# A decoder step's tail: three tiles of the last expert's rows placed ahead of the returned rows, and one gate unit's low half on GpSimd

## The diff under test

Three things are moved. (1) In the last expert step VectorE copies its half of the result ahead of one unit's low half, and ScalarE instead of VectorE copies the spilled rows' result. SyncE waits for the scatters itself, where GpSimd passed the signal on. (2) The low half of gate unit `N_GATE` goes from VectorE to GpSimd, behind a wait for VectorE's one-hots (`lists_in`). `last_product` and `last_add` of tiles 1 and 2 go ahead of `head`; a semaphore `row_add` counts the additions. The load of the final gain is issued later. (3) In the final norm the sigmoids of the last columns come earlier on ScalarE, gated columns earlier on VectorE, and the third tile's left scaling goes from ScalarE to VectorE.

```diff
+LAST_ADD = [1, 2, 3, 7, 9]
+PAIR_ADD = [4, 5, 6, 8, 10]
...
 # SyncE
-            sp.wait_ge(pairs_full, 1)
+            sp.wait_ge(scattered, 16 * (STEPS - 1))
+            sp.wait_ge(spill_out, 32)
             for half_of, signal in ((slice(0, C), head_in), (slice(C, D), pair_in[0])):
                 sp.dma_start(...)
             for t in range(1, TILES):
-                if t >= 2:
-                    sp.wait_ge(*low_done(N_GATE + t - 2))
+                sp.wait_ge(*low_done(N_GATE + t - 2))
...
-                sp.wait_ge(y_left, i + 1)
+                sp.wait_ge(y_left, i + 1 if i < VECTOR_LEFT else i)
...
 # GpSimd
-            g.wait_ge(spill_dve, SP_RES)
+            g.wait_ge(spill_act, SP_RES)
             nc.gpsimd.indirect_dma_start(pairs..., spill_res, ...).then_inc(spill_out, 16)
+            g.wait_ge(lists_in, 3)
+            split_low(N_GATE)
...
-            g.wait_ge(scattered, 16 * (STEPS - 1))
-            g.wait_ge(spill_out, 32)
-            nc.gpsimd.memset(token[:, 1:2], 0.0).then_inc(pairs_full, 1)
             split_low(N_GATE + 2)
...
 # ScalarE, last_step
                 hidden_high(e0)
                 result(step_unit(e0, 5), e0 - 1)
+                act.wait_ge(spill_pe, SP_DOWN)
+                copy(spill_res, bank[2][:, 0:2 * P]).then_inc(spill_act, 1)
...
 # ScalarE, the end
             normed_high(2, GATE)
+            load_final_gain()
...
             right_square(7)
+            gate_sigmoid(9)
             left_norm(1)
-            gate_sigmoid(9)
+            gate_sigmoid(10)
             right_square(8)
-            left_norm(2)
-            gate_sigmoid(10)
             right_square(9)
...
 # VectorE, last_step
                 split_low(N_GATE - 2)
+                result(step_unit(e0, 5), e0 - 1)
+                hidden_low(e0)
                 split_low(N_GATE - 1)
-                hidden_low(e0)
-                result(step_unit(e0, 5), e0 - 1)
-                v.wait_ge(spill_pe, SP_DOWN)
-                nc.vector.tensor_copy(spill_res, bank[2][:, 0:2 * P]).then_inc(spill_dve, 1)
...
             last_rows()
-            split_low(N_GATE)
             split_low(N_GATE + 1)
...
             def combine(t):
-                last_add(t)
+                if t > 2:
+                    last_add(t)
                 v.wait_ge(pair_in[t], 16)
+                v.wait_ge(row_add, LAST_ADD[t])
...
+            def left_scale(i):
+                t = FINISH[i]
+                at = H[0:rows(t), t, 0:C]
+                v.wait_ge(norm_done, 3 * TILES + t + 1)
+                v.wait_ge(final_root, i + 1)
+                link(nc.vector.tensor_scalar(at, at, rs[0:rows(t), FINAL, t:t + 1], None, ALU.mult))
...
-            last_add(0)
+            for t in range(3):
+                last_add(t)
+            v.wait_ge(row_add, LAST_ADD[2])
             v.wait_ge(gain_in, 48)
             head(...)
...
+            gated(7)
             right_norm(0)
-            gated(7)
+            gated(8)
             right_norm(1)
-            gated(8)
-            right_norm(2)
             gated(9)
             gated(10)
+            left_scale(VECTOR_LEFT)
+            right_norm(2)
             right_norm(3)
...
 # TensorE
             last_product(0)
             last_product(1)
-            keep_clock(bank[4], 18)
+            keep_clock(bank[4], 6)
+            pe.wait_ge(row_add, LAST_ADD[0])
+            last_product(2)
+            keep_clock(bank[4], 9)
+            pe.wait_ge(row_add, LAST_ADD[2])
             pe.wait_ge(head_norm, 1)
...
-            last_product(2)
             gate_part(0, 1).then_inc(s_ps, 1)
+            pe.wait_ge(row_add, LAST_ADD[1])
             gate_rows(1)
```

More of the change, by code:

```diff
@@ L97 @@
 LAST = FINISH[-1]
+VECTOR_LEFT = 2
+LAST_ADD = [1, 2, 3, 7, 9]
+PAIR_ADD = [4, 5, 6, 8, 10]
 MIX_BANKS = [0, 1, 5, 0, 1]
@@ L110 @@
 SP_LIST, SP_ROWS, SP_GATE, SP_UP, SP_INNER, SP_DOWN = range(1, 7)
-SP_ROWS_SB, SP_SILU, SP_INNER_SB = range(1, 4)
+SP_ROWS_SB, SP_SILU, SP_INNER_SB, SP_RES = range(1, 5)
 GENERAL = 6 + 1 + OVERFLOW_MAX + 6
-SP_PICKED, SP_LISTED, SP_MUL, SP_RES = range(TILES, TILES + 4)
+SP_PICKED, SP_LISTED, SP_MUL = range(TILES, TILES + 3)
 def expert_at(s):
@@ L399, in hybrid_layer @@
         head_lo = sem("head_lo")
-        pair_add = sem("pair_add")
+        row_add = sem("row_add")
         gate_root = sem("gate_root")
@@ L496, in low_done @@
                 return lo_pool, n - DVE_LOWS + 1
-            if n == N_GATE + 2:
-                return lo_pool, N_LOW - DVE_LOWS + 1
-            return lo_dve, DVE_LOWS + n - N_LOW + (1 if n < N_GATE + 2 else 0) + 6 * d
+            if n in (N_GATE, N_GATE + 2):
+                return lo_pool, N_LOW - DVE_LOWS + 1 + (n - N_GATE) // 2
+            return lo_dve, DVE_LOWS + n - N_LOW + (n < N_GATE + 2) - (n > N_GATE) + 6 * d
         def wait_used(eng, n, d=0):
@@ L634, in _ @@
                     wait_all(sp, (v_gu, j))
+                sp.wait_ge(pairs_full, 1)
             for n in range(N_GATE + 2, N_UNITS):
                 load_unit(n)
-            sp.wait_ge(pairs_full, 1)
+            sp.wait_ge(scattered, 16 * (STEPS - 1))
+            sp.wait_ge(spill_out, 32)
             for half_of, signal in ((slice(0, C), head_in), (slice(C, D), pair_in[0])):
@@ L956, in _ @@
                         overflow_gather(j + 1)
-            g.wait_ge(scattered, 16 * (STEPS - 1))
-            g.wait_ge(spill_out, 32)
-            nc.gpsimd.memset(token[:, 1:2], 0.0).then_inc(pairs_full, 1)
+                nc.gpsimd.memset(token[:, 1:2], 0.0).then_inc(pairs_full, 1)
             split_low(N_GATE + 2)
@@ L1313, in _, with load_final_gain @@
             split_high(N_GATE + 2)
-            src = a["norm_final_g"].rearrange("(o d) -> o d", o=1)
-            act.dma_start(gain_final[:, :], src.to_broadcast([P, D])).then_inc(final_gain_in, 16)
+            def load_final_gain():
+                src = a["norm_final_g"].rearrange("(o d) -> o d", o=1)
+                act.dma_start(gain_final[:, :], src.to_broadcast([P, D])).then_inc(final_gain_in, 16)
             def gate_square(t):
@@ L1320, in gate_square @@
                     act.wait_ge(head_add, 1)
-                act.wait_ge(pair_add, t + 1)
+                act.wait_ge(row_add, PAIR_ADD[t])
                 act.wait_ge(sq_done, 2 * TILES + t)
@@ L1982, in last_add @@
                 v.wait_ge(last_ps, t + 1)
-                link(nc.vector.scalar_tensor_tensor(out=H[0:r, t, :], in0=pair[t % 2][0:r, :], scalar=last_w[0:r, t:t + 1],
-                                                    in1=H[0:r, t, :], op0=ALU.mult, op1=ALU.add))
+                nc.vector.scalar_tensor_tensor(out=H[0:r, t, :], in0=pair[t % 2][0:r, :], scalar=last_w[0:r, t:t + 1],
+                                               in1=H[0:r, t, :], op0=ALU.mult, op1=ALU.add).then_inc(row_add, 1)
             def combine(t):
                 r = rows(t)
-                last_add(t)
+                if t > 2:
+                    last_add(t)
                 v.wait_ge(pair_in[t], 16)
+                v.wait_ge(row_add, LAST_ADD[t])
                 link(nc.vector.scalar_tensor_tensor(out=H[0:r, t, :], in0=pair_rows[t][0:r, 0:D], scalar=w1[0:r, t:t + 1],
@@ L1993, in combine @@
                 nc.vector.scalar_tensor_tensor(out=H[0:r, t, :], in0=pair_rows[t][0:r, D:2 * D], scalar=w2[0:r, t:t + 1],
-                                               in1=H[0:r, t, :], op0=ALU.mult, op1=ALU.add).then_inc(pair_add, 1)
+                                               in1=H[0:r, t, :], op0=ALU.mult, op1=ALU.add).then_inc(row_add, 1)
             def gained(t):
@@ L2001, in gained @@
                 v.wait_ge(gain_in, 48)
-                v.wait_ge(pair_add, t + 1)
+                v.wait_ge(row_add, PAIR_ADD[t])
                 nc.vector.tensor_tensor(two[0:r, (t % 2) * D:(t % 2 + 1) * D], H[0:r, t, :], gain[0:r, :],
@@ L2037, in right_norm, with head @@
                                                in1=gain_final[0:r, C:], op0=ALU.mult, op1=ALU.mult).then_inc(y_sb, 1)
-            def head(half_of, arrived, added, made):
+            def left_scale(i):
[4 more added lines that the diff above has]
+                link(nc.vector.tensor_scalar(at, at, rs[0:rows(t), FINAL, t:t + 1], None, ALU.mult))
+            def head(half_of, arrived, added, count, made):
                 row = two[:, half_of]
@@ L2047, in head @@
                                                in1=H[:, 0, half_of], op0=ALU.mult, op1=ALU.add).then_inc(added, 1)
-                v.wait_ge(added, 1)
+                v.wait_ge(added, count)
                 nc.vector.tensor_tensor(row, H[:, 0, half_of], gain[:, half_of], ALU.mult).then_inc(made, 1)
-            last_add(0)
+            for t in range(3):
+                last_add(t)
+            v.wait_ge(row_add, LAST_ADD[2])
             v.wait_ge(gain_in, 48)
-            head(slice(0, C), head_in, head_add, head_norm)
-            head(slice(C, D), pair_in[0], pair_add, norm_done)
```

(4 more changed lines are left out.)

## The program it belongs to

```python
h = x + mix                                            # 512 prompt rows + 64 sample rows, D = 1024
h = h + hierarchical_moe(rms_norm(h, norm_ffn_g), ...) # 16 experts, top 2 of one group, D_EXPERT = 512
gate = sigmoid(rms_norm(h, norm_ple_g) @ w_ple_gate)   # (576 x 1024) @ (1024 x 1024)
h = h + (p @ w_ple_proj) * gate
y = rms_norm(h, norm_final_g)
```

## Where the time went without the edit

| what | value |
|---|---|
| median of 3 runs | 607.9 us |
| the profiled execution's own time | 606.56 us |
| its span in the trace | 604.8 us |
| TensorE busy | 585.1 us (97%) |
| VectorE busy | 498.9 us (82%) |
| ScalarE busy | 357.4 us (59%) |
| GpSimd busy | 195.0 us (32%) |
| mean granted TensorE clock | 0.986 |

### Profiler output for the unedited kernel

How to read it: one execution, slowest core, us unless ns; L and a number is a source line. 1 busy time by engine, 2 the same in 40 slices (tenths; PEclk the granted TensorE clock), 3 DMA queues, 4 the chain that set the end, 5 groups by cost and what they waited for, 6 DMA issues and landing times.

```text
span 604.8 us, 9493 instructions
## 1 busy us (share of the span) xinstructions
PE 585.1 (97%) x3295; PEld 489.8 (81%) x3295; DVE 498.9 (82%) x560; ACT 357.4 (59%) x378; POOL 195.0 (32%) x224
## 2 busy tenths in 40 slices
PE   8999999999999899999999999999999999899994
PEld 6999978987887678888888888888888888687783
DVE  4689997997644766999999999999998986888476
ACT  6722424425535627778777777777787775632256
POOL 8063955995200020123322322321321410321124
PEclk9999999999999889999999999999999999999997
DMA  9988211026252437899999999999999986880004
GB/s 249 284 225 310 71 69 53 18 79 231 80 178 88 140 122 264 305 318 403 394 378 374 379 395 372 394 387 382 386 366 384 397 306 233 268 296 0 1 1 156
DMA packets 74920, 147.21 MB, mean 243 GB/s; under 512 B 10012, under 2 KB 21884, under 8 KB 74431
## 3 DMA queue, kind: packets, MB, share of 16 engines
q1 hardware_dynamic: 68133, 132.69, 62.0%
q0 software_dynamic: 5008, 9.55, 4.2%
q10 hardware_dynamic: 1746, 4.53, 2.3%
HBM read 140.70 MB, written 14.00 MB: 256 GB/s over the span
## 4 chain that ended last, share of the span: by engine, by line
PE 81%; DVE 9%; ACT 2%; POOL 2%; issue 2%; DMA 2%; POOLq 0%; ACTq 0%; DVEq 0%
PE pair L2105 21%; PE pair L2107 20%; PE pair L2106 20%; PE pair L2194 7%; PE pair L2129 4%; DVE pair L1523 2%; PE pair L2182 1%; PE pair L2114 1%; PE pair L2115 1%; PE pair L2509 1%; DMA raw<-pairs 1%; ACT act L997 1%; DMA pairs<-wide,conv 1%; POOL lo L698 1%; POOL two L740 1%
## 5 line engine op out<-in xcount | busy, mean ns | idle before, releaser
L1451 DVE TENSOR_TENSOR lo<-raw,hi 128x2048 fp32r<-128x2048 f32 x104 | 235.8, 2290 | 40.9 <-ACT hi L997 40.4
L997 ACT ACTIVATE hi<-raw 128x2048 fp32r<-128x2048 f32 (+1 forms) x114 | 215.0, 1902 | 51.2 <-PE pair L2107 31.3
L2105 PE MATMUL pair<-hi,act 128*128 128x512 f32 (+1 forms) x580 | 232.6, 401 | 0.8 <-issue 0.5
L2107 PE MATMUL pair<-hi,act 128*128 128x512 f32 (+1 forms) x580 | 226.2, 390 | 0.0
L2106 PE MATMUL pair<-lo,act 128*128 128x512 f32 (+1 forms) x580 | 226.0, 390 | 0.0
L2105 PEld LDWEIGHTS pair<-hi,act 128*128 128x128 f32 (+1 forms) x580 | 109.1, 188 | 29.0 <-DVE lo L1451 3.4
L2107 PEld LDWEIGHTS pair<-hi,act 128*128 128x128 f32 (+1 forms) x580 | 109.1, 188 | 23.8
L2106 PEld LDWEIGHTS pair<-lo,act 128*128 128x128 f32 (+1 forms) x580 | 109.4, 189 | 20.9
L997 ACT ACTIVATE act<-pair 128x1024 fp32r<-128x1024 f32 (+3 forms) x50 | 38.0, 773 | 67.3 <-PE pair L2129 42.3
L891 POOL DMA_INDIRECT pairs<-two,few x15 | 38.2, 2549 | 105.2 <-DVE two L1817 105.2
L1523 DVE SCALAR_TENSOR_TENSOR pair<-conv,vecs,pair 128x512 f32<-128x512 f32 x104 | 69.5, 746 | 0.0
(11 more groups left out here) (300 smaller groups left out, 597.8 us busy)
## 6 DMA issues: line engine op xcount, KB each, us to landing
raw<-in_w_exp_gate SPq DMA_DIRECT2D x32, 1024.0 KB, 11.8
raw<-in_w_exp_up SPq DMA_DIRECT2D x32, 1024.0 KB, 11.6
raw<-in_w_exp_down SPq DMA_DIRECT2D x32, 1024.0 KB, 12.6
h<-in_x_prompt SPq DMA_DIRECT2D x8, 512.0 KB, 6.4
raw<-in_w_in SPq DMA_DIRECT2D x8, 512.0 KB, 7.6
raw<-in_w_in SPq DMA_DIRECT2D x4, 1024.0 KB, 8.2
raw<-in_w_out SPq DMA_DIRECT2D x4, 1024.0 KB, 9.6
raw<-in_w_ple_gate SPq DMA_DIRECT2D x4, 1024.0 KB, 8.7
```

Of the source, the lines that this page charges most:

```text
L997: return nc.scalar.activation(out_, in_, ACT.Copy)
L1451: nc.vector.tensor_tensor(lo[:, n % SPLIT, :], raw[:, n % RAW, :], hi[:, n % SPLIT, :].bitcast(F32), ALU.subtract).then_inc(lo_dve, 1)
L2105: mm(out_, x_hi, w_hi, start=start, stop=False)
L2107: return mm(out_, x_lo, w_hi, start=False, stop=stop)
```

## Expected

VectorE was taken to set the pace up to the second row tile's low half, then TensorE, with ScalarE, VectorE and GpSimd alternating at the end; 0.2 + 2.3 + 1.0 = 3.5 us off 607.9 gave 604.4 us, range 602.8 to 606.4.

## Measured

The kernel now needs 0.65% more time.

The changed kernel took 611.45 us (median, 609.94 to 614.27) against 607.88 us for the kernel before (605.49 to 609.49): ratio 1.0065, 95% interval 1.0052 to 1.0078. It is 0.65% slower. The profiled execution took 610.64 us, with a span of 608.9 us and a mean granted clock of 0.981.

The account below looks back on a forecast made before the run.

Parts of the forecast that it names:

- Giving one split to GpSimd saves VectorE some 0.7 us: Last expert step: GpSimd does one of two gate splits; of 2.25 us only some 0.7 counts, as VectorE's other waits for ScalarE.
- Three additions of the last expert's rows, then the head 0.2 us earlier: Last expert step: three row additions of 1.28 us stand ahead of the returned rows, to about 530.5; head 0.2 us earlier.
- The additions of tiles 1 and 2, moved away, give 2.3 us behind the head: Behind the head: two additions of 1.29 us leave the chain ending at 547.53; of 2.6 us TensorE can use about 2.3.
- 1.0 us at the end from the new order of sigmoids and scalings: Last output columns: sigmoids first and one scaling moved to VectorE bring the last gated columns earlier; counted as 1.0 us.
- The way to a slower time: GpSimd's split beside VectorE's delays low halves and additions some 3 us, TensorE idle, lower clock: 610 us; slower by over 0.5%: 0.06.

## Review

### Why the prediction was wrong

The forecast was 604.4 us, 3.5 us faster; the change made the kernel 0.65% slower (611.45 against 607.88 us).

**The main cause: GpSimd's split held up VectorE's.** The split that the change gave to GpSimd (the low half of one gate unit) ran beside the split that VectorE kept, and both read two tensors from SBUF. VectorE's took 6.30 us instead of 2.29. When only GpSimd's wait was changed, so that it began behind VectorE's split, that split took 2.29 us again and the low halves of the last expert's rows ended 4.02 us sooner; the time fell to 608.8 us (ratio to before 1.0027, 1.0005 to 1.0049, against 1.0065). The Trainium skill states this in SBUF — State Buffer, section Who interferes with whom: a VectorE instruction with two SBUF inputs contends with a GpSimd instruction that reads SBUF, the later one waiting for the whole of the other. The traces agree: VectorE's split ended 2.2 us after GpSimd's first one, and GpSimd's next then took 6.62 us instead of 4.55.

**The second part followed from the first: the clock.** While it waited for these low halves TensorE was idle for 4.61 us; its granted clock fell to 0.50, the 1.2 GHz level, and the products that place the rows came late. With 17 filler products (matmuls whose results are not used) over that wait, and the split still held for 6.31 us, the clock stayed at 1.0 and the head (the adding of tile 0's returned rows) began 1.58 us sooner. In the changed kernel the head started 5.64 us later than before; 4.02 and 1.58 make 5.60 of it.

Step by step:

- *Giving one split to GpSimd saves VectorE some 0.7 us.* This is the step that failed and turned the gain into a loss. The sum counted GpSimd's split as free for VectorE, with VectorE's remaining one at 2.25 us. The low halves ended 3.09 us later than before, not 0.7 us sooner. With the hold taken away they ended 0.93 us sooner, so the saving itself was sized well.
- *Three additions of the last expert's rows, then the head 0.2 us earlier.* Nearly right without the hold: with GpSimd's split behind VectorE's the head was ready to start 0.06 us later than before, although all three additions stood ahead of it. The sum put no wait between the additions; there the third waited 0.73 us for its products. In the changed kernel the head started 5.64 us later.
- *The additions of tiles 1 and 2, moved away, give 2.3 us behind the head.* Right: from the end of the head's last low half to that of tile 1 it is 7.64 us after and 10.14 before, 2.50 less. It only repaid part of the head's delay. TensorE did carry the rest on: the 3.06 us left at that point are 3.11 at the end.
- *1.0 us at the end from the new order of sigmoids and scalings.* This term failed too: nothing of it reached the end. Reckoned from tile 1's low half, the last sigmoid began 1.39 us earlier and the last gated column ended 1.28 us earlier, but the last scaling ended only 0.52 us earlier (53.51 against 54.03). In between, GpSimd took 1.58 us instead of 0.96 from ScalarE's last square to the last tile's scale factor. VectorE was then running two scalings with two tensors in SBUF each, and GpSimd's last operation, 0.94 us instead of 0.55, ended 0.40 us after them. That looks like the same hold, the other way round; no run tried it. The time from the last scaling to the end of the span then grew from 3.29 to 3.86 us, and the rest was lost. The stores of the four prompt tiles are issued within 5.05 us instead of 6.05; whether that is why was not tried.
- *The way to a slower time.* The rival had GpSimd's split beside VectorE's, low halves some 3 us late, TensorE idle at a lower clock, 610 us, as part of a 0.06 chance. That is what happened, though the rival gave no reason for the delay. A trace of before gave a hint that it deserved more: of the head's four additions of returned rows, the one that began while GpSimd was still splitting took 0.85 us and ended 0.55 us after GpSimd's split, the others took 0.74 or 0.75.

**What is left open.** With the split put back on VectorE and the rest of the change kept, the kernel took 609.16 us, ratio 1.0034 (1.0011 to 1.0058), so the rest of the change was no gain by itself. There the head comes 3.10 us later than before, in three parts. VectorE's one-hots end 0.96 us later: it idles 1.23 and 0.48 us about the result copy that was moved ahead of a split, where it idled 0.52 us before. (In the changed kernel this did not count: there VectorE's split still idled 0.55 us for its high half.) The way from the low halves to the head is 0.98 us longer at a clock of 1.0 (5.11 against 4.13 us), and another 1.16 us longer in this kernel, where TensorE idles 2.47 us and its clock falls. The regained 2.5 us nearly cover these: the trace ends only 0.53 us later than before (94.12 against 93.59 us from a common start). The rest of that ratio is not accounted for by one trace. No run freed both of GpSimd's splits from VectorE's two-input operations; when the first waited, the second held the head instead, whose first operation took 3.38 us in place of 0.75. So whether the three early additions pay without any hold stays open.

### What to carry to other kernels

Before giving a two-input elementwise operation to GpSimd, look at what VectorE runs in that stretch: if it reads two tensors from SBUF, the two operations may take turns, as they did here, and the move then saves VectorE nothing. Place it beside operations that read PSUM, such as the three additions of the last expert's rows, which kept their 1.28 us here. And follow any engine's delay to TensorE: an idle stretch there can cost a second time, at the lower clock.

### What the runs showed of the hardware

- Exclusion in both directions between VectorE and GpSimd: VectorE's 128 x 2048 split took 6.30 us beside GpSimd's and 2.29 without; GpSimd's took 6.62 and 4.55. It holds for the scaled addition of returned rows as well (`scalar_tensor_tensor`, 128 x 512): 3.38 instead of 0.75 us with `raw` and `h` in SBUF.
- The idle time of an instruction held in this way shows as busy time: VectorE has no gap in the profile while it waits, only a long row. A row far longer than its twins is the sign to look for.
- The length of an idle stretch alone didn't tell whether the clock fell. In the kernel with 17 filler products TensorE idled 1.35 us ahead of the placing products and the granted clock stayed at 1.0; in the kernel before it idled 0.96 us there, and the granted clock was 0.50 from 528 to 530 us.
